# GLA level scores of a hybrid encoder layer: masked multiply and GpSimd addition replaced by predicated copies on VectorE

## The edit

The masked scores of levels 1 to 7 go from PSUM straight into `acc` by predicated copies on VectorE, which write only where the mask (its bits read as unsigned integers) is not zero. The copies cover the right halves of the blocks alone, so half of the columns. GpSimd adds nothing any more and keeps its subtractions; the buffers of the products become an unused gap of the same size, and a level waits for the one before on VectorE's own count.

```diff
--- before.py
+++ after.py
@@ -17,6 +17,7 @@
 F32R = mybir.dt.float32r
 BF16 = mybir.dt.bfloat16
 I32 = mybir.dt.int32
+U32 = mybir.dt.uint32
 ALU = mybir.AluOpType
 ACT = mybir.ActivationFunctionType
 AXX = mybir.AxisListType.X
@@ -198,8 +199,7 @@
         s1_ = ExitStack()
         w_lra_hi = sb("w_lra_hi", [P, KT, RANK], F32R, s1_)
         s1_.close()
-        mtmp = sb("mtmp", [P, 2, 512], F32, s1)
-        mtmp_s = sb("mtmp_s", [DSEQ, GH, DSEQ], F32, s1)
+        sb("gap", [P, 1280], F32, s1)
         s1_ = ExitStack()
         out_lo = [sb(f"out_lo{i}", [P, KT, CB], F32R, s1_) for i in range(2)]
         s1_.close()
@@ -335,7 +335,7 @@
         names = """const_ready rows_in x_in lra_in misc_in vecs_in x1_in cols_t silu_ready mod_ready xn_ready xn_t xt_ready
             h_dve h_act h_pool hi_ready lo_ready lra_hi lra_lo h_moved ob_hi_ready ob_lo_ready cond_in
             proj_ready taken_act taken_dve xla_ps la_ready b_ps b_ready dec_ready exp_ready pd_ready lev_ps
-            lev_taken lev_added kd_ready ke_ready ke_t ket_ready st_ps st_ready qe_ready go_ps go_ready ck_t
+            lev_taken kd_ready ke_ready ke_t ket_ready st_ps st_ready qe_ready go_ps go_ready ck_t
             ck_ready z_ready l_ready sp_ready rest_ready w_ready o_ready o_taken kb_t kb_tok on_ready on_t
             wo_hi wo_lo oa_ready oa_hi_ready oa_lo_ready sig_ready m_ready m_hi_ready m_lo_ready norm_ready
             norm_t hf_out gathered0 gathered1 gathered2 sidx_ready h2_dve h2_act lg_ps lg_ready ex_in ex_out rank_in rank_ps rep_in count_ps hb_t hb_ready
@@ -612,17 +612,6 @@
             rest(second)
             pool.wait_ge(S["proj_ready"], group_index("va", 3) + 1)
             pool.memset(kb[:, :, T:T + 64], 0.0)
-            for n in range(1, LEVELS):
-                rest(second + 2 * n + 5)
-                pool.wait_ge(S["lev_taken"], n + 1)
-                if n < LEVELS - 1:
-                    pool.tensor_tensor(acc[0:64, 2, :, 0:64], acc[0:64, 2, :, 0:64],
-                                       mtmp_s[:, :, :], ALU.add)
-                for t in range(2):
-                    last = pool.tensor_tensor(acc[:, t, :, :], acc[:, t, :, :],
-                                              mtmp[:, t, :].rearrange("p (h t) -> p h t", h=GH), ALU.add)
-                last.then_inc(S["lev_added"], 1)
-
             rest(PROJECTIONS.index(group_index("bb", 0)) + 3)
 
             pool.wait_ge(S["o_ready"], KT)
@@ -1252,7 +1241,6 @@
                     last = mm(b[:, c], ket[0:64, 2, h * DK:h * DK + DK], va[0:64, 2, h * DV:h * DV + DV], start=True, stop=True)
                 last.then_inc(S["st_ps"], 1)
 
-            pe.wait_ge(S["lev_added"], LEVELS - 1)
             pe.wait_ge(S["qe_ready"], 1)
             for n in range(6):
                 t, p = divmod(n, 2)
@@ -1744,17 +1732,20 @@
                 if n == LEVELS:
                     V.tensor_copy(cross[:, :, :].rearrange("p h t -> p (h t)"), bank[6][:, :]).then_inc(S["lev_taken"], 1)
                     return
-                if n >= 2:
-                    dve.wait_ge(S["lev_added"], n - 1)
-                mask = levels[:, n, :].unsqueeze(1)
-                for t in range(2):
-                    dst = acc[:, t, :, :] if n == 0 else mtmp[:, t, :].rearrange("p (h t) -> p h t", h=GH)
-                    last = V.tensor_tensor(dst, bank[3 + t][:, :].rearrange("p (h t) -> p h t", h=GH),
-                                           mask.to_broadcast([P, GH, P]), ALU.mult)
+                parts = [(acc[:, t, :, :], bank[3 + t][:, :], levels[:, n, :], P, P) for t in range(2)]
                 if n < 7:
-                    dst = acc[0:64, 2, :, 0:64] if n == 0 else mtmp_s[:, :, :]
-                    last = V.tensor_tensor(dst, bank[5][0:64, 0:256].rearrange("p (h t) -> p h t", h=GH),
-                                           levels[0:64, n, 0:64].unsqueeze(1).to_broadcast([64, GH, 64]), ALU.mult)
+                    parts.append((acc[0:64, 2, :, 0:64], bank[5][0:64, 0:256], levels[0:64, n, 0:64], 64, 64))
+                if n:
+                    dve.wait_ge(S["lev_taken"], n)
+                for dst, src, mask, m, w in parts:
+                    src = src.rearrange("p (h t) -> p h t", h=GH)
+                    if n == 0:
+                        last = V.tensor_tensor(dst, src, mask.unsqueeze(1).to_broadcast([m, GH, w]), ALU.mult)
+                    else:
+                        size = 2 ** n
+                        mask = mask.rearrange("p (b c) -> p b c", c=size)[:, :, size // 2:size].bitcast(U32)
+                        dst, src = (v.rearrange("p h (b c) -> p h b c", c=size)[:, :, :, size // 2:size] for v in (dst, src))
+                        last = V.copy_predicated(dst, mask.unsqueeze(1).to_broadcast([m, GH, w // size, size // 2]), src)
                 last.then_inc(S["lev_taken"], 1)
 
             dve.wait_ge(S["const_ready"], 2)
```

## The program it belongs to

```
def gla_chunked(q, k, v, log_a, s0):          # 4 heads, dk 128, dv 256, chunks of 64
    def step(s, inp):
        ...
        b = jnp.cumsum(lc, axis=1)
        o_inter = jnp.einsum('bthk,bhkv->bthv', qf * jnp.exp(b), s)
        diff = b[:, :, None] - b[:, None, :]
        decay = jnp.exp(jnp.where(causal[None, :, :, None, None], diff, -jnp.inf))
        scores = jnp.einsum('bthk,bshk,btshk->bhts', qf, kf, decay)
        o_intra = jnp.einsum('bhts,bshv->bthv', scores, vf)
        ...
def token_mixer(h, sb_k_past, sb_v_past, gla_s0, p):
    proj = h @ p['w_in']
    (qa, ka, va, ga, lra, qb, kb, vb, gate_a, gate_b) = jnp.split(proj, IN_OFFSETS, axis=-1)
    ...
    log_a = jax.nn.log_sigmoid((lra @ p['w_gla_a2'] + p['b_gla_a']).astype(jnp.float32)) / GLA_TAU
    oa, s_new = gla_chunked(qa, ka, va, log_a, gla_s0)
    ...
    ob = stick_breaking(qb, k_all, v_all, sb_k_past.shape[1]).reshape(bsz, t, SB_W)
    merged = (jax.nn.sigmoid(gate_a) * (oa @ p['w_branch_a'])
              + jax.nn.sigmoid(gate_b) * (ob @ p['w_branch_b']))
    return merged @ p['w_out'], kb, vb, s_new
def trunk_layer(x, c, sb_k_past, sb_v_past, gla_s0, p):
    ...  # adaLN, token mixer, norm, then 32 experts in 4 groups, two per token
```

## Baseline

| | |
|---|---|
| time, median of 3 runs | 1024.86 us (1024.68 to 1025.63) |
| span of the profiled execution | 1023.1 us |
| busy: PE, DVE, ACT, POOL | 930.6, 430.7, 274.6, 332.1 us |
| w_lo on GpSimd (L599), all 76 | 184.4 us, mean 2441 ns |
| decay multiply on VectorE (L1739), all 8 | 40.5 us, mean 5061 ns |

### Profiler output for the unedited kernel

The page is one execution under the profiler, slowest core; times in us unless marked ns, Lnnn a source line. Parts: engine busy times, 40 slices in busy tenths (PEclk is TensorE's granted clock), DMA queues, the critical chain, the costliest instruction groups (busy, mean ns, idle before and its releaser), DMA issues.

```text
span 1023.1 us, 14681 instructions
## 1 busy us (share of the span) xinstructions
PE 930.6 (91%) x5907; PEld 621.0 (61%) x5907; DVE 430.7 (42%) x879; ACT 274.6 (27%) x453; POOL 332.1 (32%) x277
## 2 busy tenths in 40 slices
PE   1899999999999999999998999999998898899885
PEld 1689998897798988998753343444433343343331
DVE  2401068845553335658873333332323322232327
ACT  1454343342475757634140000000000000000110
POOL 7465467773224434562001111111111111111204
PEclk9999999999999999999999999999999999999998
DMA  9962434366559575468498999999999999999993
GB/s 326 322 130 83 82 84 86 92 129 167 195 167 243 178 191 213 135 234 314 192 387 336 422 425 424 425 427 425 424 425 425 426 427 426 423 427 426 426 362 109
DMA packets 61550, 295.67 MB, mean 289 GB/s; under 512 B 7577, under 2 KB 9249, under 8 KB 48634
## 3 DMA queue, kind: packets, MB, share of 16 engines
q1 hardware_dynamic: 50568, 277.41, 73.6%
q10 hardware_dynamic: 4914, 9.28, 2.6%
q0 software_dynamic: 6016, 8.26, 2.4%
HBM read 291.55 MB, written 14.70 MB: 299 GB/s over the span
## 4 chain that ended last, share of the span: by engine, by line
PE 55%; DMA 28%; DVE 7%; ACT 4%; issue 3%; POOL 2%; SPq 0%; ACTq 0%; POOLq 0%
DMA ring<-in_w_exp_up 19%; PE bank L1516 14%; PE bank L1150 7%; PE bank L1152 7%; PE bank L1151 7%; PE bank L1539 6%; DMA ring<-in_w_in 5%; DMA ring<-in_w_cond 2%; DMA expert_inputs<-hf 1%; PE bank L1101 1%; DMA ring<-in_w_branch_a 1%; PE bank L1506 1%; DVE hf L2080 1%; PE bank L1528 1%; ACT hf L1011 1%
## 5 line engine op out<-in xcount | busy, mean ns | idle before, releaser
L599 POOL TENSOR_TENSOR w_lo<-ring,w_hi 128x1024 fp32r<-128x1024 f32 x76 | 184.4, 2441 | 158.9 <-ACT w_hi L824 158.9
L1516 PE MATMUL bank<-ring,hf 128*64 128x512 f32 x992 | 220.6, 597 | 16.6 <-DMA ring<-in_w_exp_up 16.6
L1150 PE MATMUL bank<-h_hi,w_hi 128*128 128x320 f32 x576 | 184.1, 320 | 6.3 <-POOL w_lo L599 5.1
L1152 PE MATMUL bank<-h_hi,w_lo 128*128 128x320 f32 x576 | 179.3, 311 | 0.0
L1516 PEld LDWEIGHTS bank<-ring,hf 128*64 128x64 f32 x992 | 75.6, 138 | 158.8 <-issue 148.2
L1011 ACT ACTIVATE hf<-bank 64x512 f32<-64x512 f32 x31 | 18.3, 589 | 428.7 <-PE bank L1516 428.7
L1539 PE MATMUL bank<-ring,he 128*64 128x512 f32 x512 | 128.8, 649 | 0.6 <-DVE he L2084 0.5
L1151 PE MATMUL bank<-h_lo,w_hi 128*128 128x320 f32 x384 | 119.8, 312 | 0.0
L1150 PEld LDWEIGHTS bank<-h_hi,w_hi 128*128 128x128 f32 x576 | 109.3, 190 | 12.8 <-issue 7.6
L655 POOL DMA_INDIRECT xrow<-expert_inputs,sidx x31 | 31.8, 1025 | 238.7 <-DVE sidx L2050 210.4
L1152 PEld LDWEIGHTS bank<-h_hi,w_lo 128*128 128x128 f32 x576 | 109.3, 190 | 0.0
(11 more groups left out here) (409 smaller groups left out, 1300.5 us busy)
## 6 DMA issues: line engine op xcount, KB each, us to landing
ring<-in_w_exp_down SPq DMA_DIRECT2D x32, 2048.0 KB, 31.2
ring<-in_w_exp_gate SPq DMA_DIRECT2D x31, 2048.0 KB, 29.3
ring<-in_w_exp_up SPq DMA_DIRECT2D x31, 2048.0 KB, 32.8
ring<-in_w_in SPq DMA_DIRECT2D x15, 2048.0 KB, 13.9
cond_slot<-in_w_cond SPq DMA_DIRECT2D x9, 2048.0 KB, 8.4
ring<-in_w_cond SPq DMA_DIRECT2D x3, 2048.0 KB, 20.0
ring<-in_w_branch_b SPq DMA_DIRECT2D x2, 2048.0 KB, 10.5
ring<-in_w_branch_a SPq DMA_DIRECT2D x2, 2048.0 KB, 10.3
```

What stands on the lines that cost most here:

```text
L599: pool.tensor_tensor(w_lo_of[slot][:, :, c], raw[:, :, c], w_hi[:, :, c].bitcast(F32), ALU.subtract)\
L1150: mm(b, hi[:, k, c], x_hi[:, k, :], start=(k == 0), stop=False)
L1152: last = mm(b, lo[:, k, c], x_hi[:, k, :], start=False, stop=(k == KT - 1))
L1516: last = mm(bank[1][64 * q:64 * q + 64, :], xg[:, k % 4, k // 4, :], ring[s + q][:, k * FF:k * FF + FF], start=(k == 0), stop=(k == KT - 1 ...
```

## Timing with the edit

Change in run time: -0.59%.

The changed kernel takes 1018.46 us as a median of 8 runs (1016.4 to 1021.96) against 1024.17 us for 8 runs of the kernel before: the ratio is 0.9941, with a 95% interval from 0.9926 to 0.9956. The run with the profile took 1018.01 us, its span is 1016.2 us.

A forecast was written before the change was run, and what follows sets the result against it. TensorE should bound the stretch from 137 to 219 us, but a VectorE-GpSimd loop costs 7.1 us there; 6.2 us come back, so 1024.86 - 6.2 = 1018.7 us, range 1016.5 to 1021.8 us.

The forecast's parts named there:

- a loop between GpSimd and VectorE: Levels between 137 and 219 us: each engine holds up the other, low halves reach TensorE late, costing 7.1 us.
- VectorE's wait for the additions of the level before: In each level: VectorE waits for GpSimd's additions; the change removes this wait along with 4.45 us of additions.
- The hold-up of VectorE: VectorE's decay multiply, 0.81 us undisturbed, takes 7.03 us because it runs while GpSimd works and ends as GpSimd ends.
- 1.99 us for the small addition: GpSimd in each level: one of the two addition times, 1.99 and 2.46 us, spent before it makes the low halves.
- The strongest way to a slower kernel: Predicated copies shut out during GpSimd's subtractions: some 4.9 us more hold-up per level, about 1032 us; slower given chance 0.04.
- the loss of the levels: Six levels to level 8: 70.94 us where six times 10.64 is 63.84, so 7.1 us missing.
- 0.9 us lost to the arrival of weight chunks: 137 to 219 us: some lost overlap with arriving weight chunks may stay, so TensorE regains 6.2 of 7.1 us.
- 6.2: Gain in us that TensorE gets back in the stretch from 137 to 219 us, expected to reach the kernel's end.
- the 4.45 us of additions per level: GpSimd work per level that the change removes, leaving about 4.9 us of subtractions, well under TensorE's 10.64.

## Afterwards

### Why the prediction was right

**The main cause.** The kernel before lost time in a loop between GpSimd and VectorE, and the change opens it. GpSimd waited, in program order, for the masked scores of a level (3.0 us), added them (4.5 us) and made the low halves of the next two weight groups (4.7 us). VectorE's decay multiply, 0.81 us of work, could not get through while GpSimd worked back to back, took 5.4 to 7.1 us from level 2 on (7.03 us in the round from 178.98 us) and ended with the subtractions; only then came the masked scores for which GpSimd waited. The round took 12.04 us on the mean (first additions at 142.51 and 202.71 us, five rounds), while TensorE needs 10.63 us per level, so TensorE ran out of weights: it stood 4.9 us for low halves. With the additions gone the levels follow each other in 10.63 us, and the stretch of the levels takes 77.98 us in place of 86.29.

**That the loop's length decides was shown by runs.** With additions of the same length put back on scrap data, and the copies kept, the round was 11.5 us on the mean and the stretch 83.54 us. With quicker additions, a round of 10.9 us, it was 78.23 us. With the kernel before less one of its three additions, a round of 10.8 us, it was 77.98 us. With the wait for VectorE alone and no additions it was 77.98 us too. Five rounds of 10.9 us thus cost next to nothing and five of 11.5 us cost 5.6 us. Neither GpSimd's busy time nor VectorE's masked step explains these: GpSimd was as busy in the run of 78.23 us (68.42 us between 126 and 220 us) as in the kernel before (68.06), and with multiplies and additions both on VectorE, a masked step of 3.27 us in place of 0.95, the stretch was again 77.98 us and the total 1018.84 us. VectorE's wait for the additions of the level before, which the change also takes away and the prediction counted beside them, cost nothing: no idle time of VectorE in the trace before ends with an addition, and the kernel less one addition kept that wait. A weight chunk that lands late is not the cause either: ScalarE stands 2.8 us for the one that lands at 169 us before and after the change, and after it no level is late.

**The hold-up of VectorE.** The prediction read it from a multiply of 7.03 us that ended as GpSimd's work ended, and it was right. The run in which GpSimd did its additions without waiting showed it more plainly: GpSimd worked without a gap for 10.5 us, and a decay multiply that began in that time took 10.51 us. The Trainium skill, in "SBUF — State Buffer", section "Who interferes with whom", says that a VectorE instruction with two inputs in SBUF contends with GpSimd instructions that read SBUF, and one with a single SBUF input, outside some faster modes, does not. By that rule the decay multiplies are held up and the copies out of PSUM are not; the trace agrees, with 1.97 us for a decay multiply that met a subtraction and 0.95 us for three copies wholly inside one. GpSimd was held up as well, which the prediction did not see. It counted 1.99 us for the small addition; the same size on scrap data took 1.85 us beside VectorE's two log-decay subtractions (0.81 us each, two inputs in SBUF) and 0.60 us where VectorE was itself held up, so most of the 1.99 us was probably waiting too.

**The strongest way to a slower kernel** was that the predicated copies too are shut out while GpSimd subtracts. It did not happen: from level 3 on the three copies of levels 3 to 6 took about 0.95 us each time, with or without a subtraction beside them. The danger was real for the decay multiplies, though: when the additions stayed on GpSimd without the wait, the hold-up of VectorE took the gain away and the total was 1027.89 us (1019.09 to 1033.87 over ten runs, not clear of the kernel before).

**The terms of the sum.** The prediction took the loss of the levels as 7.1 us, because it counted each of six levels at 10.64 us; the last of them has no scores of the third token tile and took 9.47 us after the change, and the stretch gave back 8.3 us. Two parts of the kernel before account for nearly all of that: TensorE's waits for low halves (4.9 us), and its clock. Behind the second and the third of these waits the granted clock fell from the higher to the lower of its two levels (2.4 and 1.2 GHz): it was 0.50 from 186 to 188 and from 210 to 212 us, and 1.00 in the whole stretch after the change. There 27 products started some 0.27 us apart (185.87 to 189.39 and 209.72 to 213.31 us) and not 0.147 us, which costs 3.1 us. Together that is 8.0 of the 8.3 us. The prediction had not named the clock, but its count of the stretch contained it.

**What was given back.** The prediction allowed for 0.9 us lost to the arrival of weight chunks. In the trace after, TensorE stands 1.7 us at 211 us: a chunk of weights is on its way from 197.38 to 211.34 us, ScalarE waits for it with the high halves, in order, and so takes a finished projection late. From there the lead over the kernel before is 6.9 us (the transposes after the last projection of the stretch start at 233.69 and not at 240.59 us), and it is still 6.9 us at the end (1016.2 and 1023.1 us of span). So the gain did reach the end, as predicted. That it is the same to a tenth is chance: from expert to expert the lead lay between 5.5 and 7.8 us. Nor do the experts hang on TensorE alone: transfers of their weights make up 39% of the chain that ended last from 540 us on, before and after, and they kept the lead too. Over all runs the gain is 1024.17 - 1018.46 = 5.7 us (4.5 to 7.6 by the interval), a little under 6.2. The sum came so near partly by luck: the loss was taken 1.2 us too small, and what was given back was taken too small as well: 1.6 us and not 0.9, as the lead of 8.5 us at the end of the levels (211.27 against 219.76 us) fell to 6.9.

**What the prediction credited too broadly.** It put the gain down to the 4.45 us of additions per level. The runs show that 1.25 us less per level is enough, and that the shorter masked step helps as well, as part of the same loop: the copies alone, with additions of the old length still on GpSimd, gained 2.7 us. Once the round is near TensorE's pace, neither gives anything more.

### What to carry to other kernels

Where two engines each end the other's wait, add up the round, with the work that one is shut out by, and compare it with the pace of the engine that bounds the stretch: here all the gain came from bringing the round near that pace, and what was taken off beyond it gained nothing. An instruction whose duration is many times that of its like beside it, and which ends with another engine's work, belongs in that sum though its engine looks idle enough on the page. And a wait is not always a cost: taken away alone, it can let one engine run back to back and shut the other out.

### What the runs showed of the hardware

- A VectorE multiply with both inputs in SBUF was held up not for one GpSimd instruction but for a whole series: 10.51 us, beside eight of them (172.40 to 182.86 us) that followed each other without a gap.
- The hold-up goes both ways: a GpSimd addition of 64x256 on scrap data took 1.85 us beside two VectorE subtractions with both inputs in SBUF, and 0.60 us while VectorE itself was held up.
- The three predicated copies of a level took 1.60 us in levels 1 and 2, where they write runs of one and two elements, and 0.95 us from level 3 to level 6; in the run with the wait alone level 1 took 1.60 us while GpSimd stood idle, so it was not held up.
- The granted clock fell behind waits of TensorE of 1.45 and 2.26 us in the kernel before, but not behind one of 1.19 us there, nor behind one of 1.66 us in the changed kernel.
- On GpSimd an addition of 128x512 took 1.02 us where both inputs were the same buffer, 1.25 us where they were two.
- The times of the changed kernel scatter (1016.4 to 1021.96 us over 8 runs); those of the kernel before did so as much in another set (1023.04 to 1028.86 us over 15). The slowest three of the changed kernel's eight runs have mean granted clocks of 0.973 to 0.975, the fastest four of 0.980 to 0.983. Why the clock differs from run to run stays open.
